# Layer one's probabilities turned in squares through DRAM instead of on TensorE, and what follows from it

## The chip, the cores and the metric

The kernel runs on one core of a Trainium2 chip. The metric is device time in microseconds (us) of one execution; less is better. The engines work side by side, each through its own queue in order, and are bound to each other by semaphores: TensorE (PE; PEld is its loading of weights), VectorE (DVE), ScalarE (ACT), GpSimd (POOL) and SyncE (SP), which issues the loads of the large weights.

## What is computed

Two layers with a cross attention and a gated feed-forward behind them, for 256 tokens of width 2048, all in float32. The change lies in layer one:

```python
def hybrid_layer(x, w_in, b_in, conv_w, conv_b, conv_ln_g, conv_ln_b, sinks, w_out, b_out, ln_g, ln_b):
    proj = jnp.einsum("bsd,de->bse", x, w_in) + b_in
    c_val, c_glu, c_gate, q, k, v, a_gate = jnp.split(proj, SPLIT_POINTS, axis=-1)
    h = c_val * sigmoid(c_glu)                                   # 1024 channels
    h = causal depthwise convolution of h, 31 taps, + conv_b
    y_conv = silu(layer_norm(h, conv_ln_g, conv_ln_b)) * silu(c_gate)
    y_attn = sliding-window attention with sinks(q, k, v) * silu(a_gate)   # 16 heads of 64, 2 key heads
    y = concatenate([y_conv, y_attn]) @ w_out + b_out
    return layer_norm(2 ** 0.25 * x + y, ln_g, ln_b)
```

The attention's probabilities of a head are, for the 256 queries, three blocks of 128 x 128: queries 0 to 127 against the same keys, queries 128 to 255 against both halves. Their product with the values needs them with the keys on the partitions, so each block is transposed.

## The kernel before, in words

**The stream of steps.** The large products run as one stream of steps. A step holds two k-tiles of 128 rows of one weight matrix, 512 columns wide (256 for kv). Every weight is split into a rounded high part `hi` (ScalarE, `split_hi`, L446) and the rest `lo` (VectorE, `split_lo`, L461), every operand likewise, and a step takes three products a tile: 12 of 512 columns (`gemm`, L385 to L387) or 24 of 256 columns (`gemm_T`, L430 to L432). At step p ScalarE and VectorE split the weights of step p + 3 (`LEAD`), and may do so once step p - 1 is multiplied, since there are four slots (`NSLOT`). The SyncE queue loads the weights.

Layer one's groups, 8 steps each unless said otherwise: cm0 (steps 0 to 7), cm1 (8), q0 (16), q1 (24), kv (32), cm2 (40), cm3 (48), ag0 (56), ag1 (64), ga0 (72), ga1 (80 to 87), then the products with w_out: wo0first (4 steps, 88 to 91), wo1first (92 to 95), wo0 (96 to 99), wo1 (100 to 103), wo2 (104), wo3 (112). cm are the convolution's inputs, ag the attention's gates, ga the convolution's gates. wo0first and wo1first use the attention's half of y, wo0 and wo1 the convolution's half.

**What is laid between the steps.** All else is put by hand, by the number p of the step, into each engine's queue; the queues agree only through semaphores. The tables are `pair_slot` (the eight pairs of heads, u = 0 to 7, at steps 44, 47, ..., 65), and the offsets `SM, EX, PT, PV, NM`, `GATE` and `LN`. For the pair of slot s:

- TensorE behind step s: `scores` (L954, L957) into the banks `ps_m[0]` and `ps_m[1]`;
- VectorE at s + 1: `softmax` (L2072 to L2078), masked scores into `sS` and their maxima; ScalarE at s + 2: `exps` (L1521 to L1523) with the row sums;
- TensorE behind s + 3 and s + 4, a head each: `probs_T` (L967), three transposes into `ps_m[2]`; ScalarE at s + 4 and s + 5: `probs_copy` (L1531) into `pT`;
- TensorE behind s + 5 and s + 6, a head each: `pv` (L977 to L980), products with the values into `ps_m[3]`; VectorE at s + 7: `normalize` (L2084 to L2087) into `q_sb`.

`GATE` is 67 and 74: there VectorE multiplies half of the attention's rows by the SiLU of their gates (`gate_attn`, L2095); the operand `yattn` for w_out is then transposed on TensorE one step later, copied by ScalarE two and split by VectorE three steps later.

**The convolution.** `conv_input` (L2035) puts its input into `hT`. The taps lie on VectorE, one instruction for one tap of 128 channels: `conv` (the first tap L2056, the other 30 L2060), 8 x 31 = 248 in all. `conv_share` says how many stand in each step: 4 in steps 9 to 31, 1 in kv, 3 in steps 40 to 63, 4 from step 64 up to `LN`, the norm's step (83).

**The norm of the convolution** starts behind step `LN`: TensorE sums over the channels (`channel_parts`, L1003), ScalarE copies (`part_copy`, L1542), TensorE takes the mean (`channel_mean`, L1010); VectorE centers at LN + 2 (L2101), ScalarE squares (L1600) and loads the table for the root (L1602); TensorE sums and averages the squares behind LN + 3 and LN + 4; at LN + 5 the root (L1607) and its reciprocal; up to LN + 10 the scaling, SiLU (L1547), the gating with `gT` (L2118) and the split into `aH` and `aL` (L1553, L2122). `gT` is the SiLU of ga0 and ga1 (`columns`, L1508); for ga1 it stands at step 88. When the last quarter is split, GpSimd fetches the rows of `mem_2` (`memB`, L866, 32 DMAs), which VectorE transposes in squares behind step 108 (L2200).

**Transposes in squares.** VectorE can transpose each square of 32 x 32 by itself. The feed-forward uses it: `hb` (L2733) is stored to a DRAM tensor with the squares' places exchanged (L891, 8 DMAs) and loaded again (L895).

Of the kernel before, what the change touches and what calls it, by code (L numbers as in the profile page):

```python
# [29 lines left out]
P = 128  # L30
ALU = mybir.AluOpType
# [45 lines left out]
def stack_kernel(nc, a, out):  # L77
# [83 lines left out]
    with ExitStack() as ctx:  # L161
# [320 lines left out]
        pT = put("pT", 190, [P, 2, 3 * P])  # L482
# [32 lines left out]
        s_conv = sem("conv_taps")  # L515
        s_qt = sem("qk_transposed")
# [4 lines left out]
        s_pt = sem("probs_transposed")  # L521
        s_pTc = sem("probs_T_ready")
# [186 lines left out]
        conv_units = 8 * TAPS  # L709
# [92 lines left out]
        def _(pool):  # L802
# [59 lines left out]
            window_mask()  # L862
            pool.wait_ge(s_ycl, 4)
# [53 lines left out]
        def _(pe):  # L917
# [43 lines left out]
            def probs_T(u, h):  # L961
                n = 2 * u + h
                pe.wait_ge(s_exp, u + 1)
                if n >= 1:
                    pe.wait_ge(s_pTc, n)
                for j in range(3):
                    last = pe.transpose(ps_m[2][:, j * P:(j + 1) * P], sS[:, 2 * (u % 2) + h, j * P:(j + 1) * P], ident[:])  # L967
                last.then_inc(s_pt, 1)

            def pv(u, h):  # L970
                n = 2 * u + h
# [4 lines left out]
                o = (u % 2) * T + h * HD  # L976
                pe.matmul(ps_m[3][:, o:o + HD], pT[:, h, 0:P], v_sb[:, 0, k:k + HD], start=True, stop=True)  # L977
                o += P
                pe.matmul(ps_m[3][:, o:o + HD], pT[:, h, P:2 * P], v_sb[:, 0, k:k + HD], start=True, stop=False)
                pe.matmul(ps_m[3][:, o:o + HD], pT[:, h, 2 * P:], v_sb[:, 1, k:k + HD],  # L980
                          start=False, stop=True).then_inc(s_pv, 1)

            def attn_slot(p):
                if p in pair_slot:
                    scores(pair_slot[p])
                for h in range(2):
                    if p - PT - h in pair_slot:
                        probs_T(pair_slot[p - PT - h], h)
# [23 lines left out]
            def before_y(u):  # L1012
# [3 lines left out]
                if u == 2:  # L1016
                    pe.wait_ge(s_yat, 2)
                    pe.wait_ge(s_pTc, HEADS)

            for g in groups[:11]:  # L1020
                for j in range(g["ns"]):
# [12 lines left out]
                    if p - 1 in GATE:  # L1034
                        h = GATE.index(p - 1)
# [448 lines left out]
        def _(act):  # L1484
# [18 lines left out]

            def columns(name, dst, func, b):
# [21 lines left out]
            def probs_copy(u, h):  # L1526
                n = 2 * u + h
                act.wait_ge(s_pt, n + 1)
                if n >= 2:
                    act.wait_ge(s_pv, n - 1)  # L1530
                act.copy(pT[:, h, :], ps_m[2][:, 0:3 * P]).then_inc(s_pTc, 1)  # L1531

            def attn_slot(p):
                for h in range(2):
                    if p - PT - 1 - h in pair_slot:
                        probs_copy(pair_slot[p - PT - 1 - h], h)
# [26 lines left out]
            for g in groups[:17]:  # L1563
                for j in range(g["ns"]):
# [7 lines left out]
                    for c in range(4):  # L1572
                        if p == G[f"cm{c}"]["s0"] + 8:
                            conv_gate(c)
                    if here in (("q0", 5), ("q0", 7)):
# [12 lines left out]
                    for h in range(2):  # L1588
                        if p == GATE[h] - 1:
                            silu_gate(h)  # L1590
                        if p == GATE[h] + 2:
# [392 lines left out]
        def _(dve):  # L1984
# [57 lines left out]
            conv_order = [(j, k, c) for j in range(4) for k in range(TAPS) for c in range(2)]  # L2042
# [748 lines left out]
```

## Time and profile before

| what | value |
|---|---|
| timed runs | 1608.45, 1613.1, 1613.27 us; median 1613.1 us |
| the profiled execution | 1609.09 us, its span 1607.3 us |
| TensorE busy | 1596.6 us, granted clock 1.000 over the whole span (2.4 GHz of its two levels) |
| VectorE busy | 1056.8 us (66%) |
| ScalarE busy | 785.5 us (49%) |
| GpSimd busy | 114.5 us (7%) |
| DMA | 322.63 MB, mean 201 GB/s |

The profile is of one execution of its own; the timed runs are others. Busy time is summed over the span, so an engine that is full in one stretch can look idle on the page. Names left of `<-` are written, names right of it are read; L and a number is a line of the kernel. A bracket at the end of a row is the time that the engine stood idle before the instruction, and what ended it.

### The profile page before, as it was taken

What the parts mean: (1) busy time and instruction counts of PE and PEld (TensorE: products, weight loads), DVE (VectorE), ACT (ScalarE), POOL (GpSimd) and SP (SyncE); (2) the same over time, 40 slices, a digit from 0 to 9 for tenths busy, and PEclk for the clock granted to TensorE, in tenths of its full rate; (3) what the DMA queues carried; (4) which work ended last, traced back from release to release, by engine and by line L of the source; (5) the groups of instructions that cost most, each with busy time, mean ns of one, the idle gap of its engine ahead of it and who ended that gap; (6) DMA issues with size and microseconds to landing.
All of it is one profiled execution on the core that took longest, in us unless ns stands there. A gap on an engine that the chain in (4) does not pass through costs nothing.

```text
span 1607.3 us, 23634 instructions
## 1 busy us (share of the span) xinstructions
PE 1596.6 (99%) x8837; PEld 1357.5 (84%) x8837; DVE 1056.8 (66%) x1493; ACT 785.5 (49%) x1096; POOL 114.5 (7%) x187
## 2 busy tenths in 40 slices
PE   8999999999999999999999999999999999999999
PEld 8999889888877988888888888888888888888887
DVE  5989898889765767976666555555554455555544
ACT  4456664655544565664464644444443344444432
POOL 3000000400000000000000011111100000111100
PEclk9999999999999999999999999999999999999999
DMA  9655444698675544358544566666666556666663
GB/s 325 209 166 182 146 150 165 196 298 311 201 268 186 160 158 132 119 172 321 188 158 158 179 214 217 227 210 224 217 190 204 184 186 233 212 229 212 212 205 107
DMA packets 174428, 322.63 MB, mean 201 GB/s; under 512 B 7971, under 2 KB 44113, under 8 KB 173184
## 3 DMA queue, kind: packets, MB, share of 16 engines
q1 hardware_dynamic: 167184, 298.05, 56.5%
q0 software_dynamic: 7152, 23.33, 4.5%
q8 instruction: 61, 1.00, 0.3%
q14 instruction: 31, 0.25, 0.0%
HBM read 308.76 MB, written 12.58 MB: 200 GB/s over the span
## 4 chain that ended last, share of the span: by engine, by line
PE 98%; DMA 1%; issue 1%; POOL 0%; DVE 0%; ACT 0%; DVEq 0%; ACTq 0%; POOLq 0%
PE ps_g L385 26%; PE ps_g L387 26%; PE ps_g L386 26%; PE ps_g L430 4%; PE ps_g L431 4%; PE ps_g L432 4%; PE ps_m L308 1%; PE ps_m L1107 0%; PE ps_m L1165 0%; PE ps_m L967 0%; PE ps_m L1088 0%; POOL turned L891 0%; PE ps_g L405 0%; PE ps_g L404 0%; PE ps_g L406 0%
## 5 line engine op out<-in xcount | busy, mean ns | idle before, releaser
L461 DVE TENSOR_TENSOR lo<-raw,hi 128x1024 fp32r<-128x1024 f32 (+3 forms) x551 | 650.9, 1185 | 460.3 <-ACT hi L446 455.6
L446 ACT CAST hi<-raw 128x1024 fp32r<-128x1024 f32 (+3 forms) x551 | 561.2, 1020 | 721.5 <-PE ps_g L387 623.6
L385 PE MATMUL ps_g<-hi,aH 128*128 128x512 f32 (+3 forms) x1376 | 529.0, 384 | 0.0
L387 PE MATMUL ps_g<-hi,aL 128*128 128x512 f32 (+3 forms) x1376 | 519.8, 378 | 0.0
L386 PE MATMUL ps_g<-lo,aH 128*128 128x512 f32 (+3 forms) x1376 | 519.4, 377 | 0.0
L385 PEld LDWEIGHTS ps_g<-hi,aH 128*128 128x128 f32 x1376 | 258.8, 188 | 49.4 <-issue 3.6
L387 PEld LDWEIGHTS ps_g<-hi,aL 128*128 128x128 f32 x1376 | 258.6, 188 | 48.5
L386 PEld LDWEIGHTS ps_g<-lo,aH 128*128 128x128 f32 x1376 | 259.0, 188 | 45.9 <-issue 0.5
L430 PE MATMUL ps_g<-aH,hi 128*128 128x256 f32 x512 | 147.8, 289 | 1.2 <-DVE lo L455 1.2
L432 PE MATMUL ps_g<-aH,lo 128*128 128x256 f32 x512 | 145.6, 284 | 0.0
L431 PE MATMUL ps_g<-aL,hi 128*128 128x256 f32 x512 | 145.6, 284 | 0.0
L385 PE MATMUL ps_g<-hi,guH 128*128 128x512 f32 x336 | 130.9, 389 | 0.6 <-DVE guL L2739 0.6
L386 PE MATMUL ps_g<-lo,guH 128*128 128x512 f32 x336 | 130.8, 389 | 0.0
L387 PE MATMUL ps_g<-hi,guL 128*128 128x512 f32 x336 | 130.7, 389 | 0.0
L891 POOL DMA_DIRECT2D turned<-hb x88 | 64.5, 741 | 638.1 <-DVE hb L2733 638.1
L430 PEld LDWEIGHTS ps_g<-aH,hi 128*128 128x128 f32 x512 | 99.1, 193 | 2.8 <-DVE aL L337 1.6
L2060 DVE SCALAR_TENSOR_TENSOR cT<-hT,convw,cT 128x256 f32<-128x256 f32 x240 | 101.2, 481 | 0.0
L431 PEld LDWEIGHTS ps_g<-aL,hi 128*128 128x128 f32 x512 | 99.1, 194 | 0.0
L432 PEld LDWEIGHTS ps_g<-aH,lo 128*128 128x128 f32 x512 | 99.0, 193 | 0.0
L385 PEld LDWEIGHTS ps_g<-hi,guH 128*128 128x128 f32 x336 | 63.1, 188 | 14.0 <-DVE guL L2739 1.0
L387 PEld LDWEIGHTS ps_g<-hi,guL 128*128 128x128 f32 x336 | 63.1, 188 | 13.2
L386 PEld LDWEIGHTS ps_g<-lo,guH 128*128 128x128 f32 x336 | 63.1, 188 | 13.0
(421 smaller groups left out, 1358.6 us busy)
## 6 DMA issues: line engine op xcount, KB each, us to landing
raw<-in_w_gu_dram SPq DMA_DIRECT2D x88, 1024.0 KB, 5.1
raw<-in_w_in_dram SPq DMA_DIRECT2D x60, 1024.0 KB, 5.1
raw<-in_w_down_dram SPq DMA_DIRECT2D x44, 1024.0 KB, 5.1
raw<-in_w_out_dram SPq DMA_DIRECT2D x32, 1024.0 KB, 5.3
raw<-in_w_in_dram SPq DMA_DIRECT2D x42, 512.0 KB, 5.5
raw<-in_w_ck_dram SPq DMA_DIRECT2D x8, 1024.0 KB, 5.5
raw<-in_w_cv_dram SPq DMA_DIRECT2D x8, 1024.0 KB, 5.3
turned<-hb POOLq DMA_DIRECT2D x88, 64.0 KB, 4.4
```

Of the source, the lines that this page charges most:

```text
L308: last = pe.transpose(build_bank(name, u)[:, (2 * k + t) * P:(2 * k + t + 1) * P], src(2 * u + k, t), ident[:])
L385: pe.matmul(dst, xh, wh, start=first, stop=False)
L386: pe.matmul(dst, xh, wl, start=False, stop=False)
L387: last = pe.matmul(dst, xl, wh, start=False, stop=final)
L430: pe.matmul(dst, wh, aH[:, kk, :], start=first and ct % 2 == 0, stop=False)
L431: pe.matmul(dst, wh, aL[:, kk, :], start=False, stop=False)
L432: last = pe.matmul(dst, wl, aH[:, kk, :], start=False, stop=final and ct % 2 == 1)
L446: act.copy(step_view(hi, s), raw_view(s)).then_inc(s_hi, 1)
L461: dve.tensor_tensor(step_view(lo, s), raw_view(s), step_view(hi, s).bitcast(F32), ALU.subtract).then_inc(s_lo, 1)
L891: pool.dma_start(turned[:, :, :, t, q, :].rearrange("b r k c -> r k b c"), hb[32 * q:32 * q + 32, t, :].rearrange("r (k b c) -> r k b c", ...
L2060: dve.scalar_tensor_tensor(out=cT[:, ct, :], in0=src, scalar=w, in1=cT[:, ct, :], op0=ALU.mult, op1=ALU.add).then_inc(s_conv, 1)
```

## The change

The probabilities no longer pass through TensorE and ScalarE. At step s + 3 VectorE transposes a pair's six blocks in squares into `sB` (`probs_blocks`, one instruction of 768 columns); GpSimd stores them with four DMAs into a DRAM tensor with the squares' places exchanged, waits until they have landed, and loads the turned blocks into `pT`. `pT`, `sB` and the DRAM tensor have two banks, one for even and one for odd pairs. The value products of even and odd pairs go into two PSUM banks, `ps_m[2]` and `ps_m[3]`. GpSimd's loop stands ahead of its fetches of the memory rows.

The offsets move: value products from s + 5 and s + 6 to s + 10 and s + 11, `normalize` from s + 7 to s + 13; `GATE` from 67 and 74 to 69 and 79, and behind it the transposes of `yattn` to GATE + 3, the copies to GATE + 4, the splits to GATE + 5; `LN` from 83 to 86. The sums and the mean of the squares (LN + 3, LN + 4) thereby fall into wo0first and stand in the loop over the groups of w_out.

The first tap of each 128 channels goes to ScalarE (`first_tap`, at the step behind the one where the input is made); VectorE keeps 240 taps, 3 a step in steps 40 to 43, then 2 up to 63 and 4 from 64 on.

```diff
-        pT = put("pT", 190, [P, 2, 3 * P])
+        pT = put("pT", 190, [P, 2, 6, P])
+        sB = put("sB", 196, [P, 2, 6 * P])
+        turned1 = nc.dram_tensor("turned1", (2, 4, 32, 6, 4, 32), F32, kind="Internal").ap()
...
-        conv_units = 8 * TAPS
+        conv_units = 8 * (TAPS - 1)
...
             window_mask()
+            for u in range(HEADS // 2):
+                pool.wait_ge(s_pb, u + 1)
+                if u >= 2:
+                    pool.wait_ge(s_pr, 16 * (u - 1))
+                for q in range(4):
+                    pool.dma_start(turned1[u % 2, :, :, :, q, :].rearrange("b r x c -> r x b c"),
+                                   sB[32 * q:32 * q + 32, u % 2].rearrange("r (x b c) -> r x b c", x=6, b=4)
+                                   ).then_inc(s_pw, 16)
+                pool.wait_ge(s_pw, 16 * 4 * (u + 1))
+                if u >= 2:
+                    pool.wait_ge(s_pv, 2 * u - 2)
+                pool.dma_start(pT[:, u % 2].rearrange("p x t -> p (x t)"),
+                               turned1[u % 2].rearrange("b r x q c -> (b r) (x q c)")).then_inc(s_pr, 16)
             pool.wait_ge(s_ycl, 4)
...
-        SM, EX, PT, PV, NM = 1, 2, 3, 5, 7
-        GATE = [G["ag1"]["s0"] + 3, G["ga0"]["s0"] + 2]
-        LN = G["ga1"]["s0"] + 3
+        SM, EX, TB, PV, NM = 1, 2, 3, 10, 13
+        GATE = [G["ag1"]["s0"] + 5, G["ga0"]["s0"] + 7]
+        LN = G["ga1"]["s0"] + 6
...
-            def probs_T(u, h):
...
             def pv(u, h):
-                n = 2 * u + h
-                pe.wait_ge(s_pTc, n + 1)
-                if u >= 1:
-                    pe.wait_ge(s_yn, u)
+                pe.wait_ge(s_pr, 16 * (u + 1))
+                if u >= 2:
+                    pe.wait_ge(s_yn, u - 1)
...
-                    if p == LN + 3:
-                        channel_parts(1, sq_sb)
-                    if p == LN + 4:
-                        channel_mean(1)
...
             for g in groups[11:17]:
                 for j in range(g["ns"]):
                     gemm(pe, g, j, y_operand(yaH, aH[:, 8:]), y_operand(yaL, aL[:, 8:]), before_wo(g))
+                    if g["s0"] + j == LN + 3:
+                        channel_parts(1, sq_sb)
+                    if g["s0"] + j == LN + 4:
+                        channel_mean(1)
...
+            def first_tap(j):
+                evacuated(act, G[f"cm{j}"])
+                act.wait_ge(s_pad, 1)
+                act.wait_ge(s_colsb, 2)
+                for ct in (2 * j, 2 * j + 1):
+                    act.activation(cT[:, ct, :], hT[:, ct, 0:T], ACT.Identity, scale=convw[:, ct, 0:1],
+                                   bias=cols[:, CB + ct:CB + ct + 1]).then_inc(s_tap0, 1)
...
+            def probs_blocks(u):
+                b = 2 * (u % 2)
+                dve.wait_ge(s_exp, u + 1)
+                if u >= 2:
+                    dve.wait_ge(s_pw, 16 * 4 * (u - 1))
+                dve.transpose(sB[:, u % 2], sS[:, b:b + 2, :].rearrange("p h c -> p (h c)")).then_inc(s_pb, 1)
...
-                elif after_kv <= p < G["ag1"]["s0"]:
+                elif after_kv <= p < after_kv + 4:
                     rate = 3
+                elif after_kv <= p < G["ag1"]["s0"]:
+                    rate = 2
```

How the queues change at three places, taken from the programs (line numbers of the changed kernel differ from those before). TensorE before, between two steps of ag0: L954 and L957 are a pair's scores, L967 the transposes of the pair before it, L977 to L980 value products of the pair before that.

```order
L387 MATMUL ps_g<-hi,aL 128x512
L954 MATMUL ps_m<-kT,qT 128x128 x2
L957 MATMUL ps_m<-kT,qT 128x256 x2
L967 MATMUL ps_m<-ident,sS 128x128 x3
L977 MATMUL ps_m<-v_sb,pT 128x64
L979 MATMUL ps_m<-v_sb,pT 128x64
L980 MATMUL ps_m<-v_sb,pT 128x64
L385 MATMUL ps_g<-hi,aH 128x512
```

TensorE after, the same kind of place: L971 and L974 are the scores.

```order
L387 MATMUL ps_g<-hi,aL 128x512
L971 MATMUL ps_m<-kT,qT 128x128 x2
L974 MATMUL ps_m<-kT,qT 128x256 x2
L385 MATMUL ps_g<-hi,aH 128x512
L386 MATMUL ps_g<-lo,aH 128x512
```

The transposes are gone, and the value products stand alone behind the two other steps of the three. ScalarE before, from the first copy of the norm's sums (steps 84 to 88):

```order
L1542 COPY ln_part<-ps_m 128x256
L446 CAST hi<-raw 128x1024
L1600 ACTIVATE sq_sb<-cT 128x1024 x2
L1602 ACT_TABLE_LOAD
L1602 ACTIVATE idle_root<-ones 128x8
L446 CAST hi<-raw 128x1024 x2
L1542 COPY ln_part<-ps_m 128x256
L446 CAST hi<-raw 128x1024
L1607 ACTIVATE rstd_sb<-rstd_sb 128x256
L1508 ACT_TABLE_LOAD
L1508 ACTIVATE gT<-ps_g,cols 128x256 x4
```

ScalarE after, the same stretch (steps 87 to 91):

```order
L1544 COPY ln_part<-ps_m 128x256
L446 CAST hi<-raw 128x1024
L1604 ACTIVATE sq_sb<-cT 128x1024 x2
L1606 ACT_TABLE_LOAD
L1606 ACTIVATE idle_root<-ones 128x8
L1520 ACT_TABLE_LOAD
L1520 ACTIVATE gT<-ps_g,cols 128x256 x4
L446 CAST hi<-raw 128x1024 x2
L1544 COPY ln_part<-ps_m 128x256
L446 CAST hi<-raw 128x1024
L1611 ACT_TABLE_LOAD
L1611 ACTIVATE rstd_sb<-rstd_sb 128x256
```

ga1's columns (`gT`) and their table load moved from behind the root to ahead of the second copy, and the root has a table load of its own. VectorE after, from step 64 (L2031 takes ag0's rows out of PSUM, L2086 is the transpose in squares, L2060 the taps):

```order
L461 TENSOR_TENSOR lo<-raw,hi 128x1024
L2031 TENSOR_TENSOR stg<-ps_g,bias 128x512 x2
L2060 SCALAR_TENSOR_TENSOR cT<-hT,convw,cT 128x256 x4
L461 TENSOR_TENSOR lo<-raw,hi 128x1024
L2086 STREAM_TRANSPOSE sB<-sS 128x768
L2060 SCALAR_TENSOR_TENSOR cT<-hT,convw,cT 128x256 x4
```

Before, the same rows stand there without the transpose.

## Rows read from the trace of the kernel before

**Rows 1.** The page: busy time of the engines; the chain that ended last.

```profile
PE 1596.6 (99%) x8837; PEld 1357.5 (84%) x8837; DVE 1056.8 (66%) x1493; ACT 785.5 (49%) x1096; POOL 114.5 (7%) x187
...
PE 98%; DMA 1%; issue 1%; POOL 0%; DVE 0%; ACT 0%; DVEq 0%; ACTq 0%; POOLq 0%
```

**Rows 2.** Busy in a stretch: length, PE, PEld, DVE, ACT, POOL; clock, DMA share, GB/s.

```profile
200.00:269.00 69.00, 69.00 (x488) 63.42 (x490) 68.43 (x133) 37.18 (x61) 0.00 (x0) 1.00 0.46 154
```

**Rows 3.** TensorE in time order: start, duration, line, tile, count.

```profile
187.64 0.49 PE L954 MATMUL ps_m<-kT,qT 64*128 64x128 f32 x4
...
188.50 0.55 PE L967 MATMUL ps_m<-ident,sS 128*128 128x128 f32 x3
188.88 0.33 PE L977 MATMUL ps_m<-v_sb,pT 128*128 128x64 f32 x2
...
189.47 0.48 PE L385 MATMUL ps_g<-hi,aH 128*128 128x512 f32 x1
...
192.31 0.49 PE L967 MATMUL ps_m<-ident,sS 128*128 128x128 f32 x3
192.55 0.48 PE L385 MATMUL ps_g<-hi,aH 128*128 128x512 f32 x1
```

**Rows 4.** VectorE in time order, steps 63 to 82.

```profile
200.16 1.23 DVE L461 TENSOR_TENSOR lo<-raw,hi 128x1024 fp32r<-128x1024 f32 x1 [0.63 <-ACT hi L446]
201.31 0.15 DVE L2084 TENSOR_TENSOR den<-den,esk 128x4 f32<-128x4 f32 x1
...
202.05 1.01 DVE L2072 SCALAR_TENSOR_TENSOR sS<-ps_m,mask 128x384 f32<-128x384 f32 x2
...
207.74 1.67 DVE L2060 SCALAR_TENSOR_TENSOR cT<-hT,convw,cT 128x256 f32<-128x256 f32 x4
209.32 1.22 DVE L461 TENSOR_TENSOR lo<-raw,hi 128x1024 fp32r<-128x1024 f32 x1
...
266.82 1.69 DVE L2060 SCALAR_TENSOR_TENSOR cT<-hT,convw,cT 128x256 f32<-128x256 f32 x4
```

**Rows 5.** One line: the feed-forward's transposes in squares; durations in ns.

```profile
L2733 DVE STREAM_TRANSPOSE hb<-hn x22: 669/692/716, 930.1 to 1496.5; 128x512 f32<-128x512 f32 x22
```

**Rows 6.** ScalarE in time order, around the norm's two means.

```profile
278.58 1.28 ACT L1602 ACT_TABLE_LOAD   x1
...
279.99 1.98 ACT L446 CAST hi<-raw 128x1024 fp32r<-128x1024 f32 x2
281.87 0.36 ACT L1542 COPY ln_part<-ps_m 128x256 f32<-128x256 f32 x1
...
287.54 1.57 ACT L1508 ACTIVATE gT<-ps_g,cols 128x256 f32<-128x256 f32 x4
```

**Rows 7.** TensorE in time order: sums over the channels, second mean.

```profile
268.67 1.07 PE L1003 MATMUL ps_m<-cT,ones 128*32 128x256 f32 x16
...
278.91 1.07 PE L1003 MATMUL ps_m<-sq_sb,ones 128*32 128x256 f32 x16
...
282.88 0.60 PE L1010 MATMUL ps_m<-ln_part,wsum 128*128 128x256 f32 x2
```

**Rows 8.** VectorE: the last normed rows split; first use of the memory rows.

```profile
303.07 0.69 DVE L2122 TENSOR_TENSOR aL<-cT,aH 128x512 fp32r<-128x512 f32 x1
...
341.55 0.71 DVE L2200 STREAM_TRANSPOSE memT<-memB 128x512 f32<-128x512 f32 x1
```

**Rows 9.** GpSimd: last fetch of memory rows; the feed-forward's first round trip.

```profile
332.10 0.65 POOL L866 DMA_DIRECT2D memB<-in_mem_dram  x1 [7.78 <-issue]
...
931.74 5.90 POOL L891 DMA_DIRECT2D turned<-hb  x8 [189.81 <-DVE hb L2733]
943.12 0.56 POOL L895 DMA_DIRECT2D hnT<-turned  x1 [5.48 <-DMA turned<-hb]
```

**Rows 10.** DMA to landing: the last fetch; the feed-forward's loads (line L895).

```profile
memB<-in_mem_dram POOLq DMA_DIRECT2D x1, 64.0 KB, 5.9
...
DMA to landing us min/median/max: 4.8/5.7/6.3
```

More of the change, by code:

```diff
@@ L520, in stack_kernel @@
         s_exp = sem("exp_done")
-        s_pt = sem("probs_transposed")
-        s_pTc = sem("probs_T_ready")
+        s_pb = sem("probs_blocks_transposed")
+        s_pw = sem("probs_blocks_stored")
+        s_pr = sem("probs_T_loaded")
         s_pv = sem("pv_done")
@@ L959, in scores @@
                 last.then_inc(s_sc, 1)
-            def probs_T(u, h):
-                n = 2 * u + h
[L963 to L968, printed above, removed]
             def pv(u, h):
-                n = 2 * u + h
-                pe.wait_ge(s_pTc, n + 1)
-                if u >= 1:
-                    pe.wait_ge(s_yn, u)
+                pe.wait_ge(s_pr, 16 * (u + 1))
+                if u >= 2:
+                    pe.wait_ge(s_yn, u - 1)
                 k = u // (HEADS // KVH // 2) * HD
-                o = (u % 2) * T + h * HD
-                pe.matmul(ps_m[3][:, o:o + HD], pT[:, h, 0:P], v_sb[:, 0, k:k + HD], start=True, stop=True)
+                bank, o = ps_m[2 + u % 2], h * HD
+                p0, p1, p2 = [pT[:, u % 2, 3 * h + j, :] for j in range(3)]
+                pe.matmul(bank[:, o:o + HD], p0, v_sb[:, 0, k:k + HD], start=True, stop=True)
                 o += P
-                pe.matmul(ps_m[3][:, o:o + HD], pT[:, h, P:2 * P], v_sb[:, 0, k:k + HD], start=True, stop=False)
-                pe.matmul(ps_m[3][:, o:o + HD], pT[:, h, 2 * P:], v_sb[:, 1, k:k + HD],
+                pe.matmul(bank[:, o:o + HD], p1, v_sb[:, 0, k:k + HD], start=True, stop=False)
+                pe.matmul(bank[:, o:o + HD], p2, v_sb[:, 1, k:k + HD],
                           start=False, stop=True).then_inc(s_pv, 1)
@@ L985, in attn_slot @@
                     scores(pair_slot[p])
-                for h in range(2):
-                    if p - PT - h in pair_slot:
-                        probs_T(pair_slot[p - PT - h], h)
                 for h in range(2):
@@ L1524, in exps @@
                 last.then_inc(s_exp, 1)
[L1526 to L1531, printed above, removed]
             def attn_slot(p):
-                for h in range(2):
-                    if p - PT - 1 - h in pair_slot:
-                        probs_copy(pair_slot[p - PT - 1 - h], h)
                 if p - EX in pair_slot:
@@ L1574, in _ @@
                             conv_gate(c)
+                        if p == G[f"cm{c}"]["s0"] + 9:
+                            first_tap(c)
                     if here in (("q0", 5), ("q0", 7)):
@@ L2038, in conv_input @@
                                              ).then_inc(s_free[pair_of(g)], 1)
-            conv_order = [(j, k, c) for j in range(4) for k in range(TAPS) for c in range(2)]
+            conv_order = [(j, k, c) for j in range(4) for k in range(1, TAPS) for c in range(2)]
             conv_at = [0]
@@ L2049, in conv @@
                     ct = 2 * j + c
-                    if k == 0 and c == 0:
-                        dve.wait_ge(s_pad, 1)
-                        evacuated(dve, G[f"cm{j}"])
-                    src = hT[:, ct, k:k + T]
-                    w = convw[:, ct, k:k + 1]
-                    if k == 0:
-                        dve.tensor_scalar(cT[:, ct, :], src, w, cols[:, CB + ct:CB + ct + 1], ALU.mult,
-                                          ALU.add).then_inc(s_conv, 1)
+                    if k == 1:
+                        dve.wait_ge(s_tap0, ct + 1)
+                        if c == 0:
+                            evacuated(dve, G[f"cm{j}"])
                     else:
                         dve.wait_ge(s_conv, i - 1)
-                        dve.scalar_tensor_tensor(out=cT[:, ct, :], in0=src, scalar=w, in1=cT[:, ct, :],
-                                                 op0=ALU.mult, op1=ALU.add).then_inc(s_conv, 1)
+                    dve.scalar_tensor_tensor(out=cT[:, ct, :], in0=hT[:, ct, k:k + T], scalar=convw[:, ct, k:k + 1],
+                                             in1=cT[:, ct, :], op0=ALU.mult, op1=ALU.add).then_inc(s_conv, 1)
             def softmax(u):
@@ L2159, in _ @@
                     softmax(pair_slot[p - SM])
+                if p - TB in pair_slot:
+                    probs_blocks(pair_slot[p - TB])
                 for h in range(2):
```

17 lines of the change are left out of this document (8 added, 9 removed).

## The prediction

> **What bounds the kernel now.** I began with the page: TensorE is busy 99% of the span, and 98% of the chain that ended last is TensorE [rows 1]. So an edit pays only by what it takes out of TensorE's queue, and costs only where TensorE stands waiting. Next I asked where another engine is nearly as full. From 200 to 269 us, the end of the attention and of the convolution, VectorE is busy 68.43 of 69 us and ScalarE 37.18 [rows 2]: VectorE's queue is a second bound there, hidden only because it ends when TensorE needs it. Then I read the queues in order of time at the three places which the change touches: one pair of heads on TensorE [rows 3], the last taps on VectorE [rows 4], the norm's handshakes on ScalarE and TensorE [rows 6, 7].
>
> The sum is made against the profiled execution, 1609.1 us (span 1607.3). The timed runs, 1608.45, 1613.1 and 1613.27, have their median 4 us above it; 0.3% (4.8 us) is about what a measurement can tell from no change.
>
> **1. The transposes leave TensorE: -5.0 us.** In one pair the first three transposes take 188.50 to 188.88, 0.38 us, and the second three 192.31 to 192.55, 0.24 us [rows 3]. TensorE is entered for small products three times in three steps before and after, so nothing else goes: 0.62 x 8 pairs = 5.0 us. (ScalarE's 16 copies of the transposed probabilities go too; ScalarE has room, so I count nothing, and the eight first taps that it takes over fit in the same room.)
>
> **2. The round trip through DRAM: 0, if it is in time.** The nearest thing is the feed-forward's, which has 8 stores of 512 pieces: its first store is issued at 931.74, the load at 943.12, 11.4 us later [rows 9], and that load takes 4.8 to 6.3 us to land [rows 10]. Here there are 4 stores of 768 pieces, three quarters of the pieces: 8.5 us, at most the whole 11.4; with 0.56 us to issue the load, GpSimd's loop takes 9.1 to 12.0 us a pair, and the trip 13.9 to 18.3 us. The time there is: a step with its entry is 2.84 us (189.47 to 192.31), scores are 0.86 (187.64 to 188.50), half a pair's value products 0.59 (188.88 to 189.47) [rows 3]. A pair comes every 3 x 2.84 + 0.86 + 2 x 0.59 = 10.6 us. The squares are made about 3 us into step 3 after the scores, the products stand behind step 10: about 7 x 2.84 + 2 x 0.86 + 4 x 0.59 = 24 us, which leaves 5.7 us or more. A loop of 9.1 us keeps up. Were it 12.0, the lag would grow by 1.4 x 7 = 9.8 us, 4 more than the cover: 0 to +4 us, taken as 0.
>
> **3. The taps end too late: +2.5 us.** Before, VectorE waits for the last time at 200.16 [rows 4] and then runs without a gap to the end of the taps, 266.82 + 1.69 = 268.51; TensorE begins the sum over the channels at 268.67 [rows 7]. The slack is 0.2 us. The change puts that sum three steps later, behind step 86, and gives VectorE more to do in between, counted from the same step 63 (in the steps ahead of it VectorE still has gaps, since two taps a step replace three):
> - three more splits of 1.15 us (200.16 to 201.31), 3.5 us;
> - 90 taps where 79 stood: before 3 and 19 x 4, after 2 and 22 x 4; four take 1.58 us (207.74 to 209.32), so 11 cost 4.3 us;
> - six normalizations where four stood, 0.74 us each (201.31 to 202.05) [rows 4], 1.5 us;
> - the squares of the last two pairs: 0.69 us for 512 columns [rows 5], so between 0.7 and 1.04 for 768; 0.9 each, 1.8 us.
>
> Together 11.1 us. TensorE gets 3 x 2.84 = 8.5 us; between the steps six sets of transposes go (1.9) and three halves of value products come (1.8): 8.4 us. So TensorE waits 11.1 - 8.4 - 0.2 = 2.5 us for the last tap. The bounds are 0 (a gain in cover that I overlook) and 4.
>
> **4. The norm's second mean waits for ScalarE: +2.2 us.** Before, ScalarE ends the squares at 278.58, loads the root's table (1.28 us), does two splits (279.99 to 281.87) and copies the sums by 282.23 [rows 6]; TensorE takes the mean at 282.88 [rows 7], 0.65 us after that. With the norm three steps later, step 88 is both the squares' step and that of ga1's columns. The order shows what follows: root table, then at once the SiLU table and four columns, and only then the two splits and the copy. That is 1.28 + 1.57 us [rows 6], less 0.1 where instructions overlap, in front of a copy that had 0.65 to spare: 2.75 - 0.65 = 2.1, and 0.1 since TensorE's steps there are the shorter ones: 2.2 us. At least 1.5, at most 3.5. The first handshake, squares to sums (278.58 to 278.91), stays a near tie, 0 to 0.3 us.
>
> Behind it, the root needs its table a second time. ScalarE can load it while VectorE is still busy, so I count nothing; the products with wo need the normed rows from step 96, and by the same durations the first quarter is ready 2 to 3 us ahead.
>
> The Trainium skill speaks against this part: "ScalarE: Activation LUTs", What ACT_TABLE_LOAD costs, puts 1283 ns for the load and some 1380 ns of draining on every switch. The load agrees with the 1.28 us here; a drain is not seen: load, root and next split stand at 278.58, then within 0.13 us of its end [rows 6]. By the page the wait would be 1.4 us longer for the one load that comes new in front of the copy.
>
> **5. The memory rows: +0.5 us.** GpSimd may fetch them once the last normed rows are split (303.07 + 0.69) [rows 8]; its last fetch is issued at 332.10 [rows 9] and lands 5.9 us later [rows 10], at 338.0; VectorE takes them at 341.55 [rows 8], 3.5 us of slack. After the change they begin three steps later against TensorE's work, 8.5 us less the 2.2 that TensorE itself loses: 6.3. VectorE waits 2.8 us, with its splits three steps ahead of TensorE, which covers about that. 0 to +4 (they then lie longer beside weights and norm rows), taken as 0.5. On SyncE's queue nothing moves past anything: the norm rows wait for the last value products, step 76 where it was 71, and are issued at wo3, step 112; the weights are loaded four chunks of two steps ahead, which covers VectorE's lag.
>
> **Sum:** -5.0 + 0 + 2.5 + 2.2 + 0.5 = +0.2 us. The transposes do leave, and what they gave is lost again at the two handshakes of the norm. On the profiled execution that is 1609.3, on the median 1613.3; I say **1611 us**, between them.
>
> **Rivals.**
> *The gain stays (faster).* If the taps and the copy are in time after all, only -5.0 + 0.5 is left: 1604 to 1609 us. For it: VectorE has no part of the page's chain [rows 1], and two taps a step make room early. Against it: 68.43 of 69 us [rows 2], and an order that puts two table loads in one step. It decides at part 3: VectorE's extra work must stay under 8.4 + 0.2 = 8.6 us. Half of this case would measure as faster by over 0.3%.
>
> *The scratch is late (slower).* If stores, their landing and the load take GpSimd more than the pair's 10.6 us plus a seventh of the 5.7 us cover, 11.4 us, the last pairs' value products wait for their load; every product and split behind them waits as well. At 13 us a pair the lag is 2.4 x 7 = 17 us, 11 beyond the cover, of which the 2.5 us of part 3 are got back: +9, 1618 us on the profiled execution. For it: pieces of 128 bytes, and the feed-forward's 5.48 us from the last issue to the load [rows 9]. Against it: three quarters of its pieces.
>
> *The memory rows decide (slower).* With part 5 at its upper end and the wait of part 4 at 3.5: 0.2 + 3.5 + 1.3 = +5.0, 1614 to 1618 us.
>
> *The drain is there.* The page's 1.4 us on the new load: 1610.5 to 1614.5, no change that can be told.
>
> *It doesn't do what it says:* the order has no probability transposes on TensorE, so I give this nothing.
>
> **How the numbers follow.** Forecast 0.58, gain stays 0.20, scratch late 0.12, memory rows 0.08, drain 0.02. Faster by over 0.3%: the larger half of "gain stays" and a little of the forecast's spread, 0.15. Slower: scratch late and half of the memory rows, with a little spread, 0.19. Within 0.3%: 0.66. The range reaches from the gain kept in a run like the fastest, 1604, to the scratch late by 9 us, 1619; it holds the bounds of parts 3 to 5 in either cluster of runs.
>
> **What will show it.** Right: a period of about 10.6 us between the scores of ag0 and ag1; the sum over the channels released by VectorE's last tap after a gap of about 2 us on TensorE; the second mean released by ScalarE's copy after as much, with two table loads and ga1's columns in front of it; no wait of the value products for a DMA. Wrong: no gap at those two products (gain stays), or gaps ahead of the value products that grow with the pair and a GpSimd that never waits for squares (scratch late).

## The result, and the profile after

| | before | after |
|---|---|---|
| median of 6 runs | 1613.13 us (1608.45 to 1613.27) | 1618.28 us (1617.24 to 1621.73) |
| ratio | | 1.0042 (95%: 1.003 to 1.0055) |
| profiled execution, its span | 1609.1, 1607.3 us | 1617.2, 1615.5 us |

The change made the kernel slower by 0.42%; the profiled spans differ by 8.2 us. The medians differ by only 5.2 us, because five of the six timed runs of before lie at 1612.9 to 1613.3 us and the profiled one at 1609.1. I had forecast no change.

**The page.** Of the kernel after: busy time, and the chain that ended last [rows 1].

```profile
PE 1595.1 (99%) x8789; PEld 1354.1 (84%) x8789; DVE 1060.2 (66%) x1493; ACT 782.9 (48%) x1088; POOL 146.4 (9%) x227
...
PE 93%; DVE 3%; DMA 2%; ACT 1%; issue 1%; POOL 0%; DVEq 0%; ACTq 0%; POOLq 0%
```

The 48 transposes have left TensorE, but it is busy only 1.5 us less, and the chain, TensorE by 98% before, now runs over VectorE, DMA and ScalarE for 6%. So TensorE waits in places where it did not. The waits of TensorE between 100 and 350 us name them (us in total, times, longest); in the kernel before this view is empty.

```profile
PE ps_m L1008 <- DVE cT L2060: 3.9, 1, 3.9
PE ps_g L385 <- DVE lo L461: 3.6, 2, 2.9
PE ps_m L1015 <- ACT ln_part L1544: 2.5, 1, 2.5
```

The first and the third are parts 3 and 4 of the prediction. The second was not foreseen.

**The transposes.** TensorE of the kernel before (the pair after that of [rows 3]) and then of the kernel after, in order of time: scores of one pair of heads and of a next.

```profile
198.92 0.49 PE L954 MATMUL ps_m<-kT,qT 64*128 64x128 f32 x4
```

```profile
194.51 0.49 PE L971 MATMUL ps_m<-kT,qT 64*128 64x128 f32 x4
...
205.20 0.49 PE L971 MATMUL ps_m<-kT,qT 64*128 64x128 f32 x4
```

A pair took 198.92 - 187.64 [rows 3] = 11.28 us before and takes 10.69 now: 0.59 less, 4.7 us in eight pairs. GpSimd's loop for the scratch (start, duration, what ended its idle time):

```profile
165.42 3.44 POOL L872 DMA_DIRECT2D turned<-sB  x4
176.57 0.56 POOL L878 DMA_DIRECT2D pT<-turned  x1 [7.70 <-DMA turned<-sB]
...
186.84 3.45 POOL L872 DMA_DIRECT2D turned<-sB  x4 [3.70 <-DVE sB L2086]
```

From the first store to the load's issue the longest of the eight pairs takes 11.1 us (here), but GpSimd still comes to wait for squares, here 3.70 us, and no value product waits for a DMA. The scratch is in time.

**The last tap.** VectorE after: the last four taps and what follows.

```profile
275.15 1.66 DVE L2060 SCALAR_TENSOR_TENSOR cT<-hT,convw,cT 128x256 f32<-128x256 f32 x4
276.73 2.35 DVE L461 TENSOR_TENSOR lo<-raw,hi 128x1024 fp32r<-128x1024 f32 x2
```

TensorE after, sums and means of the norm [rows 7]:

```profile
276.95 1.94 PE L1008 MATMUL ps_m<-cT,ones 128*32 128x256 f32 x16 [3.85 <-DVE cT L2060]
...
295.06 0.67 PE L1015 MATMUL ps_m<-ln_part,wsum 128*128 128x256 f32 x2 [2.52 <-ACT ln_part L1544]
```

TensorE was ready at 273.10 and stood until 276.95. The sum itself then takes 1.94 us where it took 1.07 [rows 7]. Why shows in the windows around it (columns as in [rows 2]; the granted clock is the third number from the end):

```profile
274.00:276.00 2.00, 0.00 (x0) 0.00 (x0) 2.00 (x5) 0.24 (x1) 0.00 (x0) 1.00 1.05 410
276.00:278.00 2.00, 1.04 (x12) 0.67 (x16) 2.00 (x5) 0.00 (x0) 0.00 (x0) 0.73 0.23 86
278.00:280.00 2.00, 2.00 (x16) 1.19 (x8) 1.08 (x1) 0.37 (x1) 0.00 (x0) 0.50 0.35 66
280.00:282.00 2.00, 2.00 (x18) 2.00 (x17) 0.00 (x0) 0.00 (x0) 0.00 (x0) 0.92 1.03 395
```

After 3.85 us without work TensorE runs at a granted clock of 0.50, the lower of its two levels (1.2 of 2.4 GHz), until about 280.3. (1 - clock) x 2 us summed over these windows is 0.54 + 1.0 + 0.16 = 1.7 us, on top of the gap. VectorE is indeed the bound up to there, as [rows 2] said of the kernel before:

```profile
200.00:277.00 77.00, 73.15 (x534) 68.48 (x536) 76.52 (x150) 34.98 (x54) 9.20 (x12) 1.00 0.59 192
```

**The second mean.** ScalarE after [rows 6]:

```profile
288.39 1.28 ACT L1606 ACT_TABLE_LOAD   x1
289.69 0.21 ACT L1606 ACTIVATE idle_root<-ones 128x8 f32<-128x8 f32 x1
289.90 1.28 ACT L1520 ACT_TABLE_LOAD   x1
291.19 1.57 ACT L1520 ACTIVATE gT<-ps_g,cols 128x256 f32<-128x256 f32 x4
...
294.51 0.40 ACT L1544 COPY ln_part<-ps_m 128x256 f32<-128x256 f32 x1
```

Two table loads, ga1's columns and two splits stand ahead of the copy, and TensorE waits 2.52 us for it.

**w_out's weights are late.** SyncE issues loads in the order of its program. Before, at wo2 and wo3 (start, duration, line, what it issues):

```profile
294.28 7.53 SPq L734 DMA_DIRECT2D raw<-in_w_out_dram  x2
306.12 0.34 SPq L757 DMA_DIRECT2D bias<-in_b_out_dram  x1
306.51 13.80 SPq L734 DMA_DIRECT2D raw<-in_w_out_dram  x4
```

After:

```profile
296.12 6.54 SPq L738 DMA_DIRECT2D raw<-in_w_out_dram  x2
316.65 0.34 SPq L761 DMA_DIRECT2D bias<-in_b_out_dram  x1
317.03 7.37 SPq L738 DMA_DIRECT2D raw<-in_w_out_dram  x4
```

From 302.66 to 316.65 SyncE issues nothing. Its waits in 255 to 345 us (in total, times, longest), after and then before, say for what, and a window of that time shows that no DMA moves:

```profile
SPq L761 <- DVE x L2233: 14.8, 2, 14.0
```

```profile
SPq L757 <- DVE x L2223: 5.1, 2, 4.3
```

```profile
308.00:314.00 6.00, 6.00 (x29) 4.95 (x28) 5.18 (x7) 4.62 (x7) 0.00 (x0) 1.00 0.00 0
```

The bias of wo2 goes into the buffer that wo0's bias leaves free (`bias_used`), and wo0's bias is used when VectorE scales x by alpha, which in VectorE's program stands behind the norm's last split. The same wait is in the kernel before, 4.3 us long, and harms nothing there. The norm went three steps back, and with it that write, from 304.81 to 315.33. Behind the wait in SyncE's queue stand the chunks of w_out. When they do go out, GpSimd has just begun to fetch the memory rows. The DMA view from 295 to 350 us (KB each, median us to landing), after and then before:

```profile
raw<-in_w_out_dram SPq DMA_DIRECT2D x10, 1024.0 KB, 10.9
memB<-in_mem_dram POOLq DMA_DIRECT2D x32, 64.0 KB, 6.9
```

```profile
raw<-in_w_out_dram SPq DMA_DIRECT2D x9, 1024.0 KB, 11.1
```

The loads are slow in both; before they had been issued 10 us sooner. ScalarE after, where it waits for them:

```profile
327.63 2.00 ACT L446 CAST hi<-raw 128x1024 fp32r<-128x1024 f32 x2 [6.24 <-DMA raw<-in_w_out_dram]
337.03 1.99 ACT L446 CAST hi<-raw 128x1024 fp32r<-128x1024 f32 x2 [7.40 <-DMA raw<-in_w_out_dram]
```

The splits run ahead of TensorE, so that it waits 2.92 and 0.66 us for those behind these.

**The account.** Same instruction before and after: 0.6 us later from the first stage on, which varies from profile to profile (c3_two_moves is 0.2 us ahead of before there, e5_norm_back 0.9 behind); ga0's columns at 258.27 and 253.13, 5.1 us earlier; the first statistics of x in wo0 at 317.50 and 321.60, 4.1 later; x scaled for wo2 at 340.23 and 348.41, 8.2 later, and so to the end. Between the second and third figure (9.2 us) lie 3.85 + 1.7 + 2.5 and 1.2 us around them. Of these, 1.0 us are the second eight transposes of `yattn` on TensorE, which stand ahead of ga0's columns before and behind them after, as these rows of before and after show:

```profile
244.68 1.04 PE L308 MATMUL ps_m<-ident,q_sb 128*128 128x128 f32 x8
```

```profile
260.56 1.04 PE L308 MATMUL ps_m<-ident,q_sb 128*128 128x128 f32 x8
```

So 5.1 + 0.6 - 1.0 = 4.7 us remain for the probabilities' transposes. Between the third and fourth figure (4.1) lie the 3.6 us.

### The profile page after: what moved, and what is told of

Read it like the earlier page. It is cut to its first block, busy times and chain, and to the rows that moved or that the text cites. A ratio compares the mean times of both kernels' runs of the same rounds, so it can differ in the third digit from the quotient of the medians.

```text
span 1615.5 us, 23561 instructions
## 1 busy us (share of the span) xinstructions
PE 1595.1 (99%) x8789; PEld 1354.1 (84%) x8789; DVE 1060.2 (66%) x1493; ACT 782.9 (48%) x1088; POOL 146.4 (9%) x227
## 4 chain that ended last, share of the span: by engine, by line
PE 93%; DVE 3%; DMA 2%; ACT 1%; issue 1%; POOL 0%; DVEq 0%; ACTq 0%; POOLq 0%
PE ps_g L385 25%; PE ps_g L387 25%; PE ps_g L386 25%; PE ps_g L430 4%; PE ps_g L432 4%; PE ps_g L431 4%; DMA raw<-in_w_out_dram 1%; PE ps_m L308 1%; DVE lo L461 1%; DVE cT L2060 1%; PE ps_m L1111 0%; ACT hi L446 0%; PE ps_m L1169 0%; PE ps_m L1092 0%; POOL turned L908 0%
## 5 line engine op out<-in xcount | busy, mean ns | idle before, releaser
L2060 DVE SCALAR_TENSOR_TENSOR cT<-hT,convw,cT 128x256 f32<-128x256 f32 x240 | 100.9, 476 | 0.0
```

The source lines that it names most:

```text
L2060: dve.scalar_tensor_tensor(out=cT[:, ct, :], in0=hT[:, ct, k:k + T], scalar=convw[:, ct, k:k + 1], in1=cT[:, ct, :], op0=ALU.mult, op1=ALU ...
```

## The experiments

All are timed in five rounds beside the kernel before. The ratio is not the quotient of the two medians. The last three columns give the waits of TensorE in 100 to 350 us in each profile, by what they are for.

| run | median us | before on that chip | ratio (95%) | last tap | second mean | split weights |
|---|---|---|---|---|---|---|
| changed kernel | 1618.28 | 1613.13 | 1.0042 (1.003 to 1.0055) | 3.9 | 2.5 | 3.6 |
| e1_residual_early | 1616.12 | 1612.53 | 1.0036 (1.0022 to 1.005) | 3.9 | 2.5 | none |
| e2_no_fetch | 1615.72 | 1612.53 | 1.0028 (1.0017 to 1.004) | 3.9 | 2.5 | none |
| e3_columns_first | 1617.62 | 1612.53 | 1.004 (1.0028 to 1.0053) | 3.9 | none | 2.9 |
| b1_norm_later | 1619.01 | 1612.53 | 1.0045 (1.0031 to 1.0058) | none | 2.5 | 3.2 |
| e4_three_taps | 1616.16 | 1610.28 | 1.0036 (1.0023 to 1.0049) | none | 2.5 | 3.9 and 0.4 |
| e5_norm_back | 1620.68 | 1610.28 | 1.0056 (1.0044 to 1.0069) | 8.9, then 2.4 for `yattn` | none | none |
| e6_busy_gap | 1616.67 | 1610.28 | 1.0036 (1.0022 to 1.0049) | 0.5 | 2.5 | 2.2 |
| c1_three_moves | 1609.82 | 1610.28 | 0.9995 (0.9986 to 1.0003) | none | none | 0.4 and 0.4 |
| c2_eight_taps | 1607.08 | 1610.56 | 0.9977 (0.9967 to 0.9987) | none | none | none |
| c3_two_moves | 1612.79 | 1610.56 | 1.0014 (1.0005 to 1.0023) | 3.9 | none | none |
| b2_norm_later_two_moves | 1612.96 | 1612.7 | 1.0007 (0.9998 to 1.0016) | none | none | 0.2, and 1.6 at 359 |

The single moves (e1 to e4) take away the wait that they aim at, which the rows show; their medians lie 0.7 to 2.6 us below that of the changed kernel and the intervals of their ratios overlap its own, so what each is worth is read from the runs with several moves.

**wo0's write to x, earlier** (changed kernel); the five lines that go are the body of scaled_residual.

```diff
+                if p == LN + 3:
+                    scaled_residual(0)
...
-                keep_up(end - (6 if j == 0 else 4))
-                b = bias_slot(dve, g["name"])
-                for t in range(TT):
-                    last = dve.scalar_tensor_tensor(out=x[:, t, c], in0=x[:, t, c], scalar=ALPHA, in1=b,
-                                                    op0=ALU.mult, op1=ALU.add)
-                last.then_inc(bias_used, 1)
+                if j:
+                    keep_up(end - 4)
+                    scaled_residual(j)
```

> The changed kernel with one move: VectorE scales x by alpha and adds wo0's bias (1.3 us) right after the centering, in the gap of 6.45 us that it has before the norm's second mean, instead of behind the norm's last split. Theory 1 (SyncE stands): SyncE waits 14.0 us for that write to x before it may fetch wo2's bias, and w_out's chunks stand behind it; with the write some 25 us earlier the wait falls under 2 us, TensorE no longer waits for split weights (3.6 us in two waits, 4.1 with what refills), and the time is about 1614.2 us. Rival (the memory rows' fetch alone makes w_out's loads late): the loads still land some 11 us after their issue, TensorE still waits 3 us or more, about 1617.5 us.

SyncE's waits in 255 to 345 us:

```profile
SPq L761 <- DVE x L2114: 0.8, 1, 0.8
```

The wait fell from 14.0 to 0.8 us and TensorE's 3.6 us are gone, with the memory rows still fetched beside the loads: the rival is out. The size fell short: x scaled for wo2 comes 3.5 us earlier than in the changed kernel, but the profiled span is 2.5 us shorter (1613.0). The products with w_ck now wait 0.4 us for their weights, and the last products of the feed-forward wait 0.89 us for their operand (at 1522) where they waited 0.4.

**No fetch of the memory rows** (changed kernel).

```diff
-                    pool.dma_start(memB[32 * b:32 * b + 32, :, 32 * s:32 * s + 32],
...
+            pool.memset(memB[:], 0.5).then_inc(s_mem, 1)
```

> The changed kernel without the fetch of the memory rows (GpSimd fills the buffer with a constant instead; the keys are then of that constant). Theory 1: SyncE still stands 14 us, its load is still issued at about 317, but lands after some 5.4 us instead of 10.9, so that ScalarE waits 1 us where it waited 6.2, TensorE 0 to 1 instead of 3.6: about 1614.5 to 1615.5 us. Rival (the standing queue does it all): TensorE still waits 3 us or more, 1617.5 us or above. If this one and the one with the earlier write both take the wait away, it needs both, a queue that stood and loads that land slowly.

SyncE's wait, and the loads of w_out in 295 to 350 us:

```profile
SPq L761 <- DVE x L2229: 15.2, 2, 14.4
```

```profile
raw<-in_w_out_dram SPq DMA_DIRECT2D x10, 1024.0 KB, 6.9
```

SyncE stands as long as in the changed kernel, but the loads land in 6.9 us instead of 10.9, and TensorE does not wait. With the run before this shows that the loss needs both: a queue that has stood, and then loads that land slowly beside the fetch. The profiled run lost 5.1 us at the lower clock, summed as above, behind the two gaps that remained.

**ga1's columns first** (changed kernel): the block with columns("ga1") stands ahead of `if p == LN + 2`.

> The changed kernel with ga1's four gate columns on ScalarE ahead of the norm's squares instead of behind them. Theory: they fit in the 2.42 us that ScalarE waits for the centering, no SiLU table is loaded between root table and copy, the copy of the second sums comes 2.8 us sooner, TensorE's 2.5 us at the second mean go and 0.7 of slower steps around it: about 1615 us. Rival (the copy is held by its sums, not by what stands in front): TensorE still waits over 1.5 us there, 1617.5 us or more.

ScalarE:

```profile
284.28 1.56 ACT L1520 ACTIVATE gT<-ps_g,cols 128x256 f32<-128x256 f32 x4
286.80 2.19 ACT L1606 ACTIVATE sq_sb<-cT 128x1024 f32<-128x1024 f32 x2 [0.95 <-DVE cT L2107]
...
292.30 0.36 ACT L1544 COPY ln_part<-ps_m 128x256 f32<-128x256 f32 x1
```

The columns need no table load there and lie in the wait for the centering; the copy comes 2.2 us earlier (292.30 against 294.51), and TensorE's wait is gone. By the median alone (0.7 us less) the rival's 1617.5 would stand; the profiled run lost more at the lower clock than that of the changed kernel (5.1 us, summed as above up to 342, against 1.7), at the gaps that remained.

**The norm later, alone** (kernel before): LN is ga1's step 6 instead of 3; the second sum and mean move into wo's loop.

> The kernel before with the norm of the convolution three steps later and nothing else (transposes stay on TensorE, all taps on VectorE, same rates). Theory: the taps are in time with 8 us to spare, but the second mean waits 2.5 (3.2 with what follows) for ScalarE's two table loads and columns, and SyncE stands behind the late write to x, 3.6 to 4.1 on TensorE: 1613.1 + 7.3, about 1620 us. Rival (what was lost belongs to the taps and the scratch, the move of the norm costs little): 1615 us or less.

1619.0, 6.5 us over before, where I had expected about 1620. The two waits are the same two, without scratch, banks or ScalarE's taps: they belong to the norm's move.

**More taps ahead** (changed kernel).

```diff
+                elif after_kv <= p < G["cm2"]["s0"] + 8:
+                    rate = 2
                 elif after_kv <= p < G["ag1"]["s0"]:
-                    rate = 2
+                    rate = 3
```

> The changed kernel with three taps a step instead of two in steps 48 to 63, so that VectorE has 16 taps (6.3 us) less to do behind step 63. Theory: VectorE still stands idle some 4 us between 150 and 200, before its splits and the conv input; 16 taps fill that, the last tap ends 3 to 4 us sooner, TensorE's 3.9 us for it fall to 0 to 1, and with so short a gap its granted clock stays at 1.00 behind it (the changed kernel lost 1.7 us there at 0.5 to 0.9): about 5 us less, 1613 us. Rival (VectorE has no room there, and softmax, squares and products get later instead): the wait stays over 3 us or turns up ahead of the value products, 1617 us or more.

The wait for the last tap is gone and the clock stays at 1.00, as expected, but TensorE comes to the sum at 275.47 where it was ready at 273.10 in the changed kernel. VectorE's splits now come late during the attention; two waits of 0.4 us show, the rest of the 2.4 us is not in the waits. So half of the gain was lost again, partly as the rival has it.

**The norm back** (changed kernel): LN is ga1's step 3.

> The changed kernel with the norm of the convolution back at the step where it was before (three steps sooner). Theory: the last tap ends when it did, so TensorE stands some 8 us longer for it, about 12 us, with its clock at 0.5 for a while behind it; the second mean waits 0 to 0.5 us, x is written in time, SyncE does not stand, w_out is on time: +8.2 - 3.2 - 4.1, with 1.7 more for the clock, about 1621 us. Rival (the move of the norm was no help to the taps, only harm): 1612 to 1614 us.

TensorE stands 11.3 us (12 expected), from 264.80 to 276.14, but not for the taps alone. They end at 273.71, 8.9 us into the gap; the other 2.4 us go to the split of `yattn`, for which TensorE's program waits just ahead of the taps and which VectorE now makes behind them (it ends at 276.04). The other two waits are gone, and the clock falls to 0.50 in the gap and stays there behind it:

```profile
276.14 1.94 PE L1008 MATMUL ps_m<-cT,ones 128*32 128x256 f32 x16 [11.34 <-DVE yaL L337]
```

```profile
276.00:278.00 2.00, 1.86 (x16) 0.68 (x16) 0.04 (x1) 0.00 (x0) 0.00 (x0) 0.50 0.89 274
```

1620.7, as expected, though in part by luck: I had not counted that split. With these taps the norm's move was needed, since the taps alone would hold TensorE for 8.9 us instead of 3.9; the harm is in what it took along.

**The gap filled** (changed kernel).

```diff
+                    for i in range(28):
+                        pe.matmul(ps_m[0][:, 0:T], yaH[:, 0, 0:P], yaH[:, 0, :], start=True, stop=True)
                     pe.wait_ge(s_conv, conv_units)
```

> The changed kernel with 28 products of 128 x 256 whose result nothing reads, on TensorE in front of the sum over the channels, where it stands 3.9 us for the last tap: at 0.12 us each they take 3.4 us of that wait. Theory (a gap costs its length and then a stretch at the lower clock): the end of the taps doesn't move, the gap shrinks to about 0.5 us, the granted clock stays at 1.00 from 276 to 283, and the profiled run gets 1.7 us shorter, the median some 2: 1616 us. Rival (the clock falls for another reason, or the gap's length is all it costs): the clock is again at 0.5 behind it, or the time is within 0.5 us of the changed kernel's 1618.3.

```profile
276.00:278.00 2.00, 1.54 (x20) 0.76 (x20) 2.00 (x4) 0.06 (x1) 0.00 (x0) 1.00 0.23 78
278.00:280.00 2.00, 2.00 (x18) 2.00 (x18) 1.02 (x1) 0.32 (x1) 0.00 (x0) 1.00 0.26 49
...
294.00:296.00 2.00, 2.00 (x6) 1.59 (x5) 1.88 (x3) 1.55 (x3) 0.00 (x0) 0.50 0.31 23
```

The clock stays at 1.00 behind the filled gap, so it was the idle time that cost the clock. In this execution it fell behind the next gap instead (2.5 us, at 294), where the changed kernel's profile kept it, and again at 508 to 516. So the profiled run (1617.0 us) is 1.5 us longer than that of the changed kernel, where I had expected 1.7 less. The median is 1.6 us lower, and the shortest execution (1614.89, mean clock 1.000) 2.4 us below the shortest of the changed kernel.

**Three moves at once:** e1, e3 and e4 together.

> The changed kernel with three moves at once: wo0's write to x behind the centering, ga1's columns ahead of the squares, three taps a step in steps 48 to 63. Theory: its three waits on TensorE go or shrink under 1 us (3.9, 2.5 and 3.6), and with them the stretches at the lower clock; the 5 us of the transposes then show: span about 1605 us where the clock is full, median about 1607, faster than before by 0.3%. Rival (what is late next, the memory rows or the normed rows, takes it): 1611 us or more.

1609.8, between the two (1607 expected): all three waits are gone, yet the time is that of before. VectorE ended the taps at 267.9 and TensorE reached the sum only at 275.41, so too many taps may lie ahead; the next two runs test that. The profiled run also lost 1.7 us at the lower clock, at 502 to 506.

**Eight taps instead of sixteen, and none:** the rate is 3 in steps 48 to 55 alone (c2), or as in the change (c3).

> As the three moves at once, but with three taps a step in steps 48 to 55 alone, 8 taps (3.2 us) moved ahead instead of 16. Theory: with 16 taps VectorE ended the taps at 267.9, 7.5 us before TensorE's sum, and its splits came late in between, which cost TensorE some 2.2 us up to the sum; with 8 the last tap ends 1 to 4 us before the sum or within 1 us behind it, those late splits cost under 1 us, and the time is 1 to 2 us under that of the three moves at once, 0.2 to 0.35% under before: about 1607.5 to 1608.5 us on this chip's 1610.3 to 1612.5. Rival (the splits are not what TensorE lost there, or the wait for the last tap comes back): within 0.5 us of the three moves or above them.

> The changed kernel with two moves, wo0's write to x behind the centering and ga1's columns ahead of the squares; the taps stay as the change has them. Theory (VectorE's taps are then the one wait left): TensorE stands 3.9 us for the last tap and runs some 3 to 7 us at the lower clock behind it, nothing else; 5.7 to 7 us less than the changed kernel, about 1612 us, no difference to before that can be told. Rival (moving the taps ahead gains nothing, the two moves do it all): as fast as the three moves, 1610 us or less.

c2's VectorE and TensorE:

```profile
268.96 1.67 DVE L2060 SCALAR_TENSOR_TENSOR cT<-hT,convw,cT 128x256 f32<-128x256 f32 x4
```

```profile
273.07 1.07 PE L1008 MATMUL ps_m<-cT,ones 128*32 128x256 f32 x16 [0.29 <-issue]
```

The last tap ends at 270.63, 2.4 us before the sum, and TensorE is at the sum when the changed kernel was ready for it (273.10), without the wait. c2 takes 1607.1 us, 0.23% under before, with an interval that lies wholly below 1: it beats both kernels. c3 keeps the wait for the last tap and is 2.2 us slower than before, with an interval just above 1 where I had expected no difference.

**The norm later with the two moves, transposes kept** (kernel before).

> The kernel before with the norm three steps later, as in the run of that move alone, and with wo0's write to x behind the centering and ga1's columns ahead of the squares; the transposes stay on TensorE and the taps on VectorE. Theory: the move of the norm cost 6.7 us through two waits, both of which these two moves take away; nothing is gained by it, so the time is that of before within 0.2% (1610 to 1613 us, by the chip), 3 to 5 us above the version with eight taps ahead, which is what the transposes off TensorE are worth. Rival (the moves themselves gain, and the version with eight taps ahead owes its lead to them): 1608 us or less.

No difference to before can be told from the ratio, but the profile shows a loss that the two moves do not give back. At the first statistics of x in wo0 it is within 0.4 us of before (317.90 and 317.50); then VectorE waits for the memory rows, and TensorE for the splits behind them. VectorE, then TensorE:

```profile
346.65 0.71 DVE L2210 STREAM_TRANSPOSE memT<-memB 128x512 f32<-128x512 f32 x1 [4.74 <-DMA memB<-in_mem_dram]
```

```profile
359.43 0.47 PE L385 MATMUL ps_g<-hi,yaH 128*128 128x512 f32 x1 [1.63 <-DVE lo L461]
```

By 390 it is 2.8 us behind before (weights split at 390.63 and 387.85). The executions with a mean clock of 1.000 agree: three here, 1611.32 to 1612.96 us, and five of before, 1608.37 to 1610.34. So c2's lead over it, 1.0007 - 0.9977 = 0.30% or 4.8 us (from the two intervals I estimate 2.7 to 6.9), holds more than the transposes. The first statistics of x lie ahead of that wait: c2 has them at 313.76, 4.1 us ahead, both at a clock of 1.00 up to there. c2 differs from this run in all that the change brought, the scratch and the taps included, so no run has the transposes alone.

## Why the prediction was wrong

- **Part 1 was right.** -5.0 forecast; 4.7 by the periods and by the account, 4.1 by the rows of c2 against b2. That the ratios of these two give 4.8 is partly luck, since b2 also waits for the memory rows.
- **Part 2 was right.** No value product waits for the scratch, and GpSimd waits for squares.
- **Part 3 had the mechanism and too small a size,** 2.5 forecast, 3.85 measured, and it left out the clock, 1.7 more: 3.1 us short in all. VectorE's extra work was right. From the split at 200.16 [rows 4] to the end of the taps it took 68.4 us before, and from the same split at 197.40 to 276.81 it took 79.4 after: 11.1 more, as forecast. But the stretch was costed from step 63 as though VectorE came to it with the lead of before. It did not: the scores of one pair come 4.4 us earlier than before (198.92 and 194.51), VectorE's maxima of them only 2.8 us, as these rows of before and after show:

```profile
203.43 0.68 DVE L2077 TENSOR_REDUCE mx<-sS 128x2 f32<-128x512 f32 x1
```

```profile
197.40 1.22 DVE L461 TENSOR_TENSOR lo<-raw,hi 128x1024 fp32r<-128x1024 f32 x1
...
200.66 0.68 DVE L2077 TENSOR_REDUCE mx<-sS 128x2 f32<-128x512 f32 x1
```

  The 1.6 us between them is about what was missing. A square took 0.97 us, near the 0.9 taken.
- **Part 4 was right:** 2.2 forecast, 2.5 measured. The Trainium skill ("ScalarE: Activation LUTs", What ACT_TABLE_LOAD costs) adds a drain of some 1380 ns to every switch of the table. No drain is seen here either: 288.39 + 1.28 = 289.67, and the next instruction starts at 289.69.
- **Part 5 is the step that failed.** It said "On SyncE's queue nothing moves past anything" and that "the weights are loaded four chunks of two steps ahead, which covers VectorE's lag". SyncE's queue has a wait for VectorE in front of wo2's bias, and the norm's move pushed the write that ends it back by 10.5 us. The chunks behind it were then issued 10.5 us later, into a stretch where loads take 10.9 us to land. It was costed at +0.5; it took 3.6 us on TensorE, 3.1 us short like part 3. In the changed kernel VectorE did not wait for the memory rows as I had written (it took them at 349.73, when everything else was already 8.2 us late). That wait was hidden and not absent: where SyncE no longer stands it is 2.62 (e1), 2.87 (c2) and 4.74 us (b2), against the 2.8 forecast, and the splits' lead covers it but for 0.2 us in c2, not in b2.
- **The sum:** -5.0 + 2.5 + 2.2 + 0.5 = +0.2 became about -4.7 + 5.6 + 2.5 + 3.6 with 0.6 at the start and 0.7 around the gaps, 8.3 against the measured 8.2. The rival *the memory rows decide* gave 1614 to 1618 for a neighbouring reason; its chance was too small because I had not read SyncE's waits, where the trace of the kernel before already has the 4.3 us.

## What to carry to other kernels

When a step moves, list every semaphore that it raises, and go to each queue that waits for one: the costly waiter here was the queue of weight loads, behind a bias of 256 KB. A queue that issues in order turns one late write into late loads of everything behind it, and the loss shows a stage later, where the loads meet other traffic. And an engine that is full (76.5 of 77 us) doesn't take a shift of its work as a gift: with the two other moves, 16 taps ahead gained nothing over before, 8 gained 3.5 us.

## What the runs showed of the hardware

A gap on TensorE can cost more than its length. Behind gaps of 3.85 (changed kernel), 3.88 (c3) and 11.3 us (norm back) the granted clock was at 0.50 for some 3 to 6 us of work; behind gaps of 2.5 and 2.9 us it fell in some profiles (at 294 with the gap filled before it and without the fetch, at 338 with the columns first) and stayed at 1.00 in others (changed kernel); where the first gap was 0.5 us it stayed at 1.00.

The Trainium skill ("TensorE: Matmul & The Clock Gate", Part 1: The HAM clock gate) says that the lower clock is the default and that activity releases it. The rows agree: 1.00 up to the gap, 0.50 behind it, 1.00 again after some us of work. I had not drawn on that page when I priced the gaps, and the two priced at 2.5 and 2.2 us were priced by their length alone.

The clock falls without a gap in the rows as well. In the profile of the three moves at once, behind 32 products of 15 columns (499.1 to 502.7):

```profile
502.00:506.00 4.00, 4.00 (x15) 3.32 (x15) 2.00 (x3) 0.02 (x1) 0.00 (x0) 0.57 0.52 171
```

The profile of the kernel before has 1.00 there. Six of the thirteen profiles show this fall during or behind the same products (b1, e5, e6, c1, c3 and b2, 1.7 to 3.4 us each, summed as above), seven do not. Of the 21 executions of the kernel before beside c2, nine have a mean clock of 1.000 (1608.89 to 1609.90 us) and six 0.998 (1612.80 to 1613.78 us). That this place makes the difference is likely, but was not shown.
